# Choosing the tokens of 16 experts: strike-outs that write into the next group of 32 rows, one place search per four rounds

### What is the reference?

```python
def expert_choice_ffn(h, w_router, w_gate, w_up, w_down):
    B, T, D = h.shape
    cap = EC_CAPACITY * T // N_EXPERTS      # 128 of 1024 sample tokens, 16 of 128 prompt tokens
    aff = jax.nn.softmax(jnp.einsum('btd,de->bte', h, w_router, preferred_element_type=jnp.float32), axis=-1)
    gate, idx = lax.top_k(aff.swapaxes(1, 2), cap)
    xg = jax.vmap(lambda hb, ib: hb[ib])(h, idx)
    a = jnp.einsum('becd,edf->becf', xg, w_gate)
    u = jnp.einsum('becd,edf->becf', xg, w_up)
    y = jnp.einsum('becf,efd->becd', jax.nn.silu(a) * u, w_down) * gate[..., None].astype(h.dtype)
    return jax.vmap(lambda yb, ib: jnp.zeros((T, D), yb.dtype).at[ib.reshape(-1)].add(yb.reshape(-1, D)))(y, idx)
```

### What does the change do?

- The sample's state lies in four groups of 32 rows (two halves times 16 experts in each). A round's strike-out reads one group and writes the result into the next, so that after four rounds the four groups hold the states that the four rounds started from, and one place search over 128 rows serves all four.
- The turn to slots by rows is done by VectorE's 32x32 transposes for the lists as they are, and by TensorE for the reversed ones, and the halves are paired after it.
- The prompt's row numbers are put in their gather order by a small matmul, and the two DMAs through HBM are gone.
- The prompt tile's product and sum go from DVE to ACT (copy out of PSUM) and POOL (product, sum); the copies of the prompt's shares and gates go to ACT; both groups of four sample tiles are turned back together.

```diff
-        LATE = 32
-        aff = s.sb("aff", [LATE + E, HALF])
+        ROUNDS, BATCH = CAP_S // 8, 4
+        left = [s.sb(f"left{i}", [P, HALF]) for i in range(2)]
+        best, place = s.sb("best", [P, BATCH * 8]), s.sb("place", [P, BATCH * 8], U32)
+        best_back, place_back = s.sb("best_back", [P, BATCH * 8]), s.sb("place_back", [P, BATCH * 8])
+        best_rank, place_rank, placef_rank = s.sb("best_rank", [P, 2 * E]), s.sb("place_rank", [P, 2 * E], U32), s.sb("placef_rank", [P, E])
+        early, apart = s.sb("early", [P, E]), s.sb("apart", [P, E])
...
+        def by_tile(g):
+            return lg[:, NTS:NT, :] if g == 2 else lg[:, 0:NTS, :].rearrange("p (q h) e -> p h q e", h=2)[:, g]
+
+        def batch(n):
+            return slice(32 * (n % BATCH), 32 * (n % BATCH) + 32), slice(8 * (n // BATCH), 8 * (n // BATCH) + 8)
...
+            def sample_shares_back():
+                pe.wait_ge(prob_done, 2)
+                for q in range(NTS // 2):
+                    mm = nc.tensor.transpose(rt[0][0:2 * E, q * P:(q + 1) * P], lg[:, 2 * q:2 * q + 2, :].rearrange("p h e -> p (h e)"), keep.ident[:])
                 mm.then_inc(aff_turned, 1)
+
+            def prompt_shares_back():
+                pe.wait_ge(prob_done, 3)
+                nc.tensor.transpose(rt[0][0:E, 0:P], lg[:, NTS, :], keep.ident[:]).then_inc(aff_turned, 1)
+
+            def turn_reversed(src, bank):
+                for j in range(BATCH):
+                    rows = slice(32 * (BATCH - 1 - j), 32 * (BATCH - j))
+                    mm = nc.tensor.matmul(bank[32 * j:32 * j + 32, 0:2 * E], src[rows, :], keep.ident[rows, rows], start=True, stop=True,
+                                          tile_position=(32 * (BATCH - 1 - j), 32 * j))
+                mm.then_inc(slots_turned, 1)
...
             pe.wait_ge(topp_done, 1)
-            for n, src in enumerate((idxf, top)):
-                mm = nc.tensor.transpose(rt[1][0:CAP_P, 3 * P + n * E:3 * P + (n + 1) * E], src[:, CAP_S:SLOTS], keep.ident[0:E, 0:E])
+            nc.tensor.matmul(rt[1][:, 3 * P + 2 * E:3 * P + 2 * E + E // PG], spread_p[:].rearrange("e j r -> e (j r)"), own_group[:], start=True, stop=True)
+            for n, src in enumerate((idxf_p, top_p)):
+                mm = nc.tensor.transpose(rt[1][0:CAP_P, 3 * P + n * E:3 * P + (n + 1) * E], src[:], keep.ident[0:E, 0:E])
             mm.then_inc(slotsp_turned, 1)
-            pe.wait_ge(top_done, 1)
-            for n, src in enumerate((idxf, top)):
-                mm = nc.tensor.transpose(rt[0][:, n * E:(n + 1) * E], src[:, 0:CAP_S], keep.ident[0:E, 0:E])
-            mm.then_inc(slots_turned, 1)
+            pe.wait_ge(gated, NTS)
+            pe.wait_ge(reversed_, 1)
+            turn_reversed(best_back, acc[1][:, 0, :])
+            pe.wait_ge(reversed_, 2)
+            turn_reversed(place_back, rt[0])
...
+            act.wait_ge(acc_done, NT)
+            act.wait_ge(xn_out[NTS % NR], 16 * (NTS // NR))
+            nc.scalar.activation(xn[:, NTS % NR, :], acc[NTS % 2][:].rearrange("p h n -> p (h n)"), ACT.Copy).then_inc(last_taken, 1)
             scale_x(NTS - 1)
-            root(NTS)
+            act.wait_ge(x_done, NT)
+            nc.scalar.activation(xn[:, NTS % NR, :], x[:, NTS % XR, :], ACT.Square, accum_out=ss[:, NTS:NT]).then_inc(squared, 1)
             take_turned(NTS)
+            act.wait_ge(squared, NT)
+            nc.scalar.activation(rstd[:, NTS:NT], ss[:, NTS:NT], ACT.Sqrt, bias=eps[:], scale=1.0 / D).then_inc(rooted, 1)
             take_logits(2)
             exponent(2)
+            act.wait_ge(aff_turned, 2)
+            nc.scalar.activation(affp[:], rt[0][0:E, 0:TP], ACT.Copy).then_inc(aff_done, 1)
             scale_x(NTS)
+            act.wait_ge(slotsp_set, 1)
+            for q in range(4):
+                nc.scalar.activation(keep.gate_p[32 * q:32 * q + CAP_P, :], rt[1][0:CAP_P, 3 * P + E:3 * P + 2 * E], ACT.Copy)
...
-            pool.wait_ge(slotsp_set, 1)
-            pool.dma_start(io["prompt_rows"].rearrange("e r -> r e"), keep.slot_p[0:CAP_P, :].bitcast(F32),
-                           allow_slow_non_contiguous=True).then_inc(rows_out, 16)
-            pool.wait_ge(rows_out, 16)
-            pool.dma_start(rows_p[:].bitcast(F32), io["prompt_rows"].rearrange("(g j) r -> (j r) g", j=PG),
-                           allow_slow_non_contiguous=True).then_inc(rows_in, 16)
-            pool.wait_ge(rows_in, 16)
+            pool.wait_ge(last_taken, 1)
+            pool.wait_ge(gate_in, 32)
+            nc.gpsimd.tensor_tensor(xn[:, NTS % NR, :], xn[:, NTS % NR, :], gate[:, 1, :], ALU.mult).then_inc(last_step, 1)
+            pool.wait_ge(last_step, 1)
+            pool.wait_ge(x_in[NTS], 16)
+            pool.wait_ge(x_done, NTS)
+            nc.gpsimd.tensor_tensor(x[:, NTS % XR, :], x[:, NTS % XR, :], xn[:, NTS % NR, :], ALU.add).then_inc(x_done, 1)
+            pool.wait_ge(rows_set, 1)
...
-            def eight_best(row, val, at):
-                step(nc.vector.max(val, row))
-                nc.vector.max_index(at, val, row)
-                step(nc.vector.match_replace(row, val, row, -1.0))
-
-            def sample_rounds(first, last):
+                nc.vector.tensor_tensor(mine, mine, spread(red[:, 1, tiles], n), ALU.mult).then_inc(prob_done, 1)
+
+            def best_eight(n):
+                rows, eight = batch(n)
+                step(nc.vector.max(best[rows, eight], left[n // BATCH % 2][rows, :]))
+
+            def strike_out(n):
+                rows, eight = batch(n)
+                there, _ = batch(n + 1)
+                step(nc.vector.match_replace(left[(n + 1) // BATCH % 2][there, :], best[rows, eight], left[n // BATCH % 2][rows, :], -1.0))
+
+            def rounds(first, last):
                 for n in range(first, last):
-                    eight = slice(8 * n, 8 * n + 8)
-                    eight_best(aff[:], best[:, eight], place[:, eight])
+                    best_eight(n)
+                    strike_out(n)
+
+            def find(m):
+                eight = slice(8 * m, 8 * m + 8)
+                return nc.vector.max_index(place[:, eight], best[:, eight], left[m % 2][:])
...
-            sample_rounds(0, 3)
-            add_tile(NTS)
-            sample_rounds(3, 8)
+            shares_shift(1)
+            shares_divide(1)
+            dve.wait_ge(aff_turned, 1)
+            nc.vector.tensor_copy(left[0][0:2 * E, :], rt[0][0:2 * E, :]).then_inc(aff_done, 1)
+            dve.wait_ge(aff_done, 1)
+
+            rounds(0, 5)
+            find(0)
+            link(nc.vector.tensor_tensor(own_place[:], keep.ident[0:E, 0:PG], keep.ident[0:E, PG:E], ALU.add))
+            link(nc.vector.tensor_reduce(own_group[:], keep.ident[0:E, 0:E].rearrange("e (g j) -> e g j", j=PG), axis=AX.X, op=ALU.add))
+            rounds(5, 11)
             reciprocal(NTS)
-            shares(2)
-            sample_rounds(8, 9)
-            take_shares(2)
+            shares_shift(2)
+            find(1)
+            shares_divide(2)
+            rounds(11, 12)
+            dve.wait_ge(aff_done, 2)
             for n in range(CAP_P // 8):
                 eight = slice(8 * n, 8 * n + 8)
-                eight_best(affp[:], top[:, CAP_S + 8 * n:CAP_S + 8 * n + 8], placep[:, eight])
-            step(nc.vector.tensor_copy(idxf[:, CAP_S:SLOTS], placep[:]))
-            nc.vector.tensor_scalar(idxf[:, CAP_S:SLOTS], idxf[:, CAP_S:SLOTS], float(TS), None, ALU.add).then_inc(topp_done, 1)
-            sample_rounds(9, 10)
+                step(nc.vector.max(top_p[:, eight], affp[:]))
+                step(nc.vector.max_index(placep[:, eight], top_p[:, eight], affp[:]))
+                if n < CAP_P // 8 - 1:
+                    step(nc.vector.match_replace(affp[:], top_p[:, eight], affp[:], -1.0))
+            step(nc.vector.tensor_copy(idxf_p[:], placep[:]))
+            step(nc.vector.tensor_scalar(idxf_p[:], idxf_p[:], float(TS), None, ALU.add))
+            nc.vector.tensor_tensor(spread_p[:], own_place[:].unsqueeze(2).broadcast_to([E, PG, CAP_P]),
+                                    idxf_p[:].unsqueeze(1).broadcast_to([E, PG, CAP_P]), ALU.mult).then_inc(topp_done, 1)
+            rounds(12, 13)
             dve.wait_ge(slotsp_turned, 1)
+            nc.vector.tensor_copy(rows_p[:], rt[1][:, 3 * P + 2 * E:3 * P + 2 * E + E // PG]).then_inc(rows_set, 1)
             nc.vector.tensor_copy(keep.slot_p[0:CAP_P, :], rt[1][0:CAP_P, 3 * P:3 * P + E]).then_inc(slotsp_set, 1)
-            for q in range(4):
-                nc.vector.tensor_copy(keep.gate_p[32 * q:32 * q + CAP_P, :], rt[1][0:CAP_P, 3 * P + E:3 * P + 2 * E])
-            sample_rounds(10, CAP_S // 8)
-
-            step(nc.vector.tensor_copy(late[:, 0, :], best[LATE:LATE + E, CAP_S - 1::-1]))
-            step(nc.vector.tensor_copy(late[:, 1, :], place[LATE:LATE + E, CAP_S - 1::-1]))
-            step(nc.vector.tensor_scalar(late[:, 1, :], late[:, 1, :], float(HALF), None, ALU.add))
```

(23 more changed lines are left out.)

### Where does the old version spend its time?

How to read it: one execution, slowest core, us unless ns; L and a number is a source line. 1 busy time by engine, 2 the same in 40 slices (tenths; PEclk the granted TensorE clock), 3 DMA queues, 4 the chain that set the end, 5 groups by cost and what they waited for, 6 DMA issues and landing times. The chain is left out here.

```text
span 3856.3 us, 60194 instructions
## 1 busy us (share of the span) xinstructions
PE 3351.6 (87%) x24369; PEld 2502.2 (65%) x24369; DVE 2309.1 (60%) x3530; ACT 1731.7 (45%) x2640; POOL 657.5 (17%) x544
## 2 busy tenths in 40 slices
PE   6979969677869999999799975877879599999996
PEld 1459945466746666666699964656767466666664
DVE  5253333685478887878621443434663778887875
ACT  2131145202346655566311134657863366655554
POOL 0011041342100000000210001507741000000000
PEclk9989979788979999999899987988989799999998
DMA  5143187425458888887444238117444478888876
GB/s 176 82 158 98 57 277 231 136 89 170 155 190 295 285 290 292 293 286 281 161 134 129 70 124 282 28 34 234 144 154 147 170 290 295 291 293 289 295 281 230
DMA packets 364072, 763.48 MB, mean 198 GB/s; under 512 B 88616, under 2 KB 204887, under 8 KB 361608
## 3 DMA queue, kind: packets, MB, share of 16 engines
q1 hardware_dynamic: 343530, 699.73, 51.3%
q0 software_dynamic: 17648, 59.50, 6.3%
q10 hardware_dynamic: 2618, 0.40, 0.1%
HBM read 640.89 MB, written 119.29 MB: 197 GB/s over the span
## 5 line engine op out<-in xcount | busy, mean ns | idle before, releaser
L2624 DVE TENSOR_TENSOR moe_w_low<-ffn_w,moe_w_high 128x1024 fp32r<-128x1024 f32 x768 | 898.9, 1220 | 83.8 <-ACT moe_w_high L2547 81.2
L2547 ACT ACTIVATE moe_w_high<-ffn_w 128x1024 fp32r<-128x1024 f32 x768 | 780.8, 1054 | 198.5 <-DMA ffn_w<-moe_w_gate 127.9
L2465 PE MATMUL moe_small<-ffn_w,ffn_xpT 128*16 128x512 f32 x2048 | 238.3, 594 | 0.0
L2443 PE MATMUL moe_G<-moe_w_high,moe_xT_high 128*128 128x512 f32 x512 | 185.4, 443 | 11.1 <-DVE moe_xT_low L2587 9.4
L237 PE MATMUL proj_mm<-proj_hT_low,proj_w_high 128*128 128x384 f32 x576 | 193.2, 335 | 0.0
L237 PE MATMUL proj_mm<-proj_hT_high,proj_w_low 128*128 128x384 f32 x576 | 193.1, 335 | 0.0
L237 PE MATMUL proj_mm<-proj_hT_high,proj_w_high 128*128 128x384 f32 x576 | 193.1, 335 | 0.0
L237 PE MATMUL proj_mm<-proj_w_high,proj_hT_high 128*128 128x416 f32 (+1 forms) x504 | 178.2, 353 | 12.1 <-POOL proj_hT_low L357 9.1
L2393 POOL DMA_INDIRECT scratch_x<-moe_yp,keep_slot_p x32 | 42.4, 1324 | 817.1 <-DVE moe_yp L2612 817.1
L237 PE MATMUL proj_mm<-proj_w_high,proj_hT_low 128*128 128x416 f32 (+1 forms) x504 | 176.8, 351 | 0.0
L237 PE MATMUL proj_mm<-proj_w_low,proj_hT_high 128*128 128x416 f32 (+1 forms) x504 | 175.7, 349 | 0.0
(11 more groups left out here) (507 smaller groups left out, 7234.2 us busy)
## 6 DMA issues: line engine op xcount, KB each, us to landing
ffn_w<-moe_w_gate SPq DMA_DIRECT2D x256, 512.0 KB, 6.4
ffn_w<-moe_w_up SPq DMA_DIRECT2D x256, 512.0 KB, 7.2
ffn_w<-moe_w_down SPq DMA_DIRECT2D x256, 512.0 KB, 5.9
attnrun_m_w<-w_ada SPq DMA_DIRECT2D x40, 1024.0 KB, 10.6
scratch_spec<-front_room SPq DMA_DIRECT2D x8, 1536.0 KB, 5.0
scratch_conv<-proj_zf POOLq DMA_DIRECT2D x24, 512.0 KB, 3.0
hyena_spec<-scratch_spec SPq DMA_DIRECT2D x32, 384.0 KB, 3.3
scratch_tm<-proj_tm SPq DMA_DIRECT2D x45, 208.0 KB, 1.9
```

The costliest lines, as they stand in the source:

```text
L2443: mm = nc.tensor.matmul(bank[:, half, :], stat[a][:, k, :], cut[b][:, half * BANK:(half + 1) * BANK], start=k == 0 and i == 0, stop=k == K ...
L2465: nc.tensor.matmul(out, stat, w, start=k == 0, stop=k == KD - 1, tile_position=(0, 32 * q)).then_inc(small_done, 1)
L2547: nc.scalar.activation(w_high[n % CUT_ROOM][:], raw_rows(wall, n), ACT.Copy).then_inc(w_up, 1)
L2624: nc.vector.tensor_tensor(w_low[n % CUT_ROOM][:], raw_rows(wall, n), w_high[n % CUT_ROOM][:].bitcast(F32), ALU.subtract).then_inc(w_cut, 1)
```

### How long did it take before?

| what | us |
|---|---|
| time, median of 3 runs | 3854.77 (3851.05 to 3860.45) |
| the profiled execution's own time | 3858.44 |
| its span in the trace | 3856.3 |
| busy: PE / DVE / ACT / POOL | 3351.6 / 2309.1 / 1731.7 / 657.5 |
| layer 1: first round of the sample starts | at 1045.9 |
| layer 1: two maxima in a row, without prompt work between | at 1077.24 and 1079.40 |
| value load ahead of a place search, of a strike-out | 0.08, 0.06 |
| layer 1: last round ends | at 1088.05 |
| layer 1: prompt tile's sum on DVE (1.23 long) ends | at 1054.9 |
| layer 1: copies of the prompt's shares and gates on DVE | 0.28, 0.69 |
| layer 1: strike-out in the prompt's 128 values, with its value load | 0.33 |
| layer 1: prompt's logits back from PE | at 1062.7 |
| layer 1: gathers of the prompt's tokens issued | at 1084.81 and 1086.17 |

### What did the forecast say?

VectorE alone was taken to bound the end of each layer's token choice: 13.7 us less work, 1.7 lost waiting, rows 12 us earlier, 0.5 off for gathers, leaving 11.5 a layer, 23 in all: 3832 us, range 3826 to 3839.

### What happened to the run time?

Faster: a run takes 0.78% less time than it did.

| | before | after |
|---|---|---|
| time, median us (four runs each) | 3856.74 (3851.05 to 3860.45) | 3823.65 (3822.15 to 3828.54) |
| ratio | | 0.9922, 95% interval 0.9909 to 0.9935 |
| the profiled execution's own time, its span | 3858.44, 3856.3 | 3823.14, 3821.1 |
| busy: PE / DVE / ACT / POOL | 3351.6 / 2309.1 / 1731.7 / 657.5 | 3342.4 / 2290.6 / 1734.9 / 662.9 |

The account below looks back on a forecast made before the run.

Parts of the forecast that it names:

- The searches: In each layer's choice of tokens on VectorE: 12 of 16 place searches go, about 9.1 us with their value loads.
- VectorE's gain to the sample's rows: From the first round to the sample rows' copy: 13.7 us less VectorE work a layer, rows set 12 us earlier.
- waiting for the prompt's logits: In the choice, VectorE, now early, waits some 1.7 us for the logits of the prompt tile, ready some 1.4 us later.
- the numbering: Chip-side numbering, new work on VectorE in each layer's choice: adds about 0.7 us.
- The prompt tile's sum on GpSimd: The prompt tile's product and sum leave VectorE, 2.4 us; GpSimd needs 2.4 us a pass where VectorE takes 1.22.
- The end of the stage: From the fetch to the experts' first work: 5.5 us, the fetch's landing and the prompt rows' turning, both stay.
- gathers that meet the last weights: Prompt gathers before the experts meet the last weight loads and may land a little late: 0.5 us taken off.
- The two small DMAs: Ahead of the prompt gathers, which no longer wait for them; no size given.

### Why was the forecast right in direction and too small?

- **The main cause, half foreseen.** The forecast was 3832 us, 23 less than before, faster with a chance of 0.93; measured were 3823.65, 2.4 us under the lower end of its range, 33 less at the medians. Per layer the traces show 17.2 and 18.4 us gained (the second with 1.9 of scatter ahead of the choice) where 11.5 had been forecast: 10.9 from VectorE's rounds, which were foreseen, 6.8 and 6.7 from a wait of TensorE ahead of them and the slow products behind it, which were not, and 0.5 to 1.2 given back between the fetch and the experts.
- **The step that failed.** The forecast's sum began with the first round of the choice and took everything ahead of it as unchanged. But the change also turns both groups of four tiles' shares (the softmax's results) back together, late. Before, TensorE turned the first group in the middle of tile 6's products, waited 3.29 us for shares that came late behind a table load of ScalarE (1.28 us), and ran the next twelve products at a granted clock of 0.50. With this turn alone moved behind tile 6's products, and nothing else changed, the kernel before took 3846.4 us instead of 3856.4, and each layer's time up to the first round of the choice fell by 6.2 us; with the wait and the turn alone put back, the changed kernel took 3838.3 instead of 3823.65. So 10 to 15 of the 33 us belong to the place of one turn. The wait cost more than its length: of 6.7 us in layer 1 the wait and the turn were 4.2, the slower products 2.45. The Trainium skill, "TensorE: Matmul & The Clock Gate", section "Part 1: The HAM clock gate", says that the slow state is the default and that activity releases it; the trace agrees, with a granted clock of 0.50 over the first 5.3 us of products behind the wait. The wait could have been read from the trace before, where it is one line of 3.3 us in TensorE's waits.
- **The searches.** Said: 12 place searches of 0.76 us, 9.1 a layer, all on the path. The path was right, the term too large. Before, a round took 2.16 us from maximum to maximum, and after, without its search, 1.52: 0.64 a search, 7.7 for twelve. With a search put back into every round of the changed kernel the round took 2.20 us, 0.68 a search, and the kernel 3833.3 us. The value load ahead of the next step overlaps the end of the search; durations had been added where starts should have been subtracted.
- **VectorE's gain to the sample's rows.** Said: 13.7 us less work, 1.7 of it lost in waiting for the prompt's logits, 12 in all. Measured: 10.9 in both layers. The wait didn't come: in layer 1 the logits were back from TensorE at 1057.5, and VectorE asked at 1060.2. In its place the searches gave 1.4 us less than said, and an addition of row masks (16 rows of 8 numbers), part of the 0.7 us that had been put down for the numbering, took 1.86 us alone, as it lay beside a pass of GpSimd; without that pass it took 0.13. That the total of 12 came within 1.1 us of the measured 10.9 is luck in part: a wait that didn't come stood against these two misses.
- **The prompt tile's sum on GpSimd.** Said: 2.4 us of VectorE's time saved. With the sum back on VectorE the kernel took 3823.3 us, the same; the rounds grew by 0.8 us a layer only, as the mask addition fell to 0.13 us.
- **The end of the stage.** Said: 5.5 us from the fetch to the experts, and half a microsecond more for gathers that meet the last weights. Measured 6.0 and 6.5. The prompt's gathers took 5.8 and 6.3 us to land instead of 4.7 and 4.7, and TensorE waited 1.5 us in layer 1 and 2.0 in layer 2 for them. Right in kind, and a little small in layer 2; no run shows that it was the weights that they met.
- **The two small DMAs.** The forecast named them as gone but gave them no price, and no run isolates them. Before, 10.1 us passed from the first one's issue to the first gather's, hidden behind the rounds; the gathered tokens were there 0.4 us after TensorE was ready for them. Now it waits 1.5 us for the gathers without those DMAs, so that with them the end would lie some 10 us a layer later, an estimate from these numbers. By it most of VectorE's 10.9 us would not have reached the end of the stage without this part of the change; this wasn't tried.

### What carries over to other kernels?

Before pricing the stage that a change names, put every moved wait of the diff beside the wait view of the engine that does it: a 3.3 us wait in a run of dense matmuls cost 6.2 us, nearly twice its length. Once an engine that sets the end is relieved, ask for the next one in line; here TensorE waited 1.5 to 2.0 us for the gathers of the prompt tokens after 11 us were gone. And price an instruction by the distance between starts, not by its duration with its gaps.

### What was not expected of the hardware?

- A small operation of VectorE that starts beside an operation of GpSimd can last as long as that does. The timeline of the kernel after:

```profile
1048.45 2.34 POOL L2237 TENSOR_TENSOR out_x<-out_x,out_xn 128x1024 f32<-128x1024 f32 x1
...
1048.95 1.85 DVE L2338 TENSOR_TENSOR out_own_place<-keep_ident 16x8 f32<-16x8 f32 x1
```

  Both end at about 1050.8; without GpSimd's pass the same instruction took 0.13 us. The maxima and strike-outs beside GpSimd's passes kept their 0.68 us. The Trainium skill, "SBUF — State Buffer", section "SBUF: two separate sides", calls the port pair that the two engines share an exclusive lock: of a GpSimd operation and a VectorE operation with two SBUF inputs, the one that starts first has the pair for its whole instruction, and the other is blocked. The trace agrees: GpSimd's pass began 0.5 us earlier, and the addition, with two inputs in SBUF, ended with it. The same stood in the kernel before, where an addition that takes 1.22 us elsewhere took 3.42:

```profile
1006.34 2.40 POOL L2203 TENSOR_TENSOR outw_mix_low<-outw_mix_raw,outw_mix_high 128x1024 fp32r<-128x1024 f32 x1 [11.62 <-ACT outw_mix_high L2133]
...
1006.40 3.42 DVE L2230 TENSOR_TENSOR out_x<-out_x,out_xn 128x1024 f32<-128x1024 f32 x1
```

- A place search costs the same over 128 rows (0.69 us), 48 rows (0.68) and 32 rows (0.68), at 512 values a row.
- How long the lower clock lasts after the same 3.29 us wait differs: 5.3 and 5.2 us of products in the two layers before, 2.4 and 5.1 us in the changed kernel with the wait put back.
